# The store of a pass's output rows moves from GpSimd's queue to ScalarE's

## The edit

ScalarE issues the two small loads of `gate2_row` and, as the last thing in each pass, the store of `y_row`. GpSimd keeps the fetch alone, which so stands behind no store.

```diff
--- before.py
+++ after.py
@@ -509,20 +509,12 @@
             pool.wait_ge(tables_ready, 1)
             n_passes = pool.value_load(passes_i[0:1, 0:1], min_val=NE, max_val=MAX_PASSES)
 
-            pool.wait_ge(resid_ready, 2 * NT)
-            for h in range(2):
-                pool.dma_start(gate2_row[PT * h:PT * h + PT, :],
-                               mod_dram[:, 3 * D + h * CW:3 * D + (h + 1) * CW].broadcast_to([PT, CW])).then_inc(y_stored, 16)
             with pool.Fori(0, n_passes) as p:
                 p1, p2 = pool.snap(p + 1), pool.snap(p + 2)
-                first_slot = pool.value_load(ybase_i[0:1, bass.ds(p, 1)], min_val=0, max_val=SEQ * TOPK)
-                y_at = y_dram[bass.ds(first_slot, PT), :].rearrange("t (h d) -> h t d", h=2)
                 pool.wait_ge(xt_done, p1)
                 pool.wait_ge(ids_ready, p2)
                 pool.reg_add(last_row, half_rows, SEQ)
                 fetch_tokens()
-                pool.wait_ge(y_ready, p2)
-                pool.dma_start(y_at, y_row[:]).then_inc(y_stored, 16)
 
             pool.wait_ge(experts_over, 1)
             for n in range(NT):
@@ -727,14 +719,21 @@
             tokens_in(1)
             sc.wait_ge(tables_ready, 1)
             sc.wait_ge(resid_ready, 2 * NT)
+            for h in range(2):
+                sc.dma_start(gate2_row[PT * h:PT * h + PT, :],
+                               mod_dram[:, 3 * D + h * CW:3 * D + (h + 1) * CW].broadcast_to([PT, CW])).then_inc(y_stored, 16)
             n_passes = sc.value_load(passes_i[0:1, 0:1], min_val=NE, max_val=MAX_PASSES)
             with sc.Fori(0, n_passes) as p:
                 p1, p2 = sc.snap(p + 1), sc.snap(p + 2)
+                first_slot = sc.value_load(ybase_i[0:1, bass.ds(p, 1)], min_val=0, max_val=SEQ * TOPK)
+                y_at = y_dram[bass.ds(first_slot, PT), :].rearrange("t (h d) -> h t d", h=2)
                 for b in range(2):
                     sc.wait_ge(unit_used[UPC * b + UPC - 1], p1)
                     sigmoids(b, p1)
                     act_in(b, p1)
                 tokens_in(p2)
+                sc.wait_ge(y_ready, p2)
+                sc.dma_start(y_at, y_row[:]).then_inc(y_stored, 16)
 
             stored = sc.snap(n_passes * 16 + 32)
             sc.wait_ge(unit_used[UNITS - 1], n_passes)
```

## The program it belongs to

```python
logits = (xt @ router_w + router_b).astype(jnp.float32)
top_val, top_idx = lax.top_k(logits, TOP_K)              # 4 of 32
gates = jax.nn.softmax(top_val, axis=-1)
...
gu = xb @ w_gu[e] + b_gu[e]                              # 1024 -> 2048
x_glu = jnp.minimum(gu[:, 0::2], SWIGLU_LIMIT)
x_lin = jnp.clip(gu[:, 1::2], -SWIGLU_LIMIT, SWIGLU_LIMIT)
act = x_glu * jax.nn.sigmoid(SWIGLU_ALPHA * x_glu) * (x_lin + 1)
y = act @ w_dn[e] + b_dn[e]                              # 1024 -> 1024
...
out = jax.ops.segment_sum(ys, slot_tok)                  # back to tokens
x = x + gate2 * out
```

## The kernel as it stood

| | before |
|---|---|
| time, median of 3 | 1760.25 us (1759.38 to 1765.16) |
| the profiled execution | 1760.62 us, span 1759.0 us |
| busy: PE / DVE / ACT / POOL | 85% / 28% / 12% / 8% |
| DMA over the span | 488.97 MB, mean 278 GB/s |
| packet time, share of 16 engines: SyncE queue / GpSimd queue / ScalarE queue | 65.0% / 6.0% / 2.2% |
| chain that ended last | PE 36%, SyncE's queue 35%, DMA 9%, DVE 5% |
| in it, the issue of expert weights | 34% |

### Its profile

How to read it: one execution, slowest core, us unless ns; L and a number is a source line. 1 busy time by engine, 2 the same in 40 slices (tenths; PEclk the granted TensorE clock), 3 DMA queues, 4 the chain that set the end, 5 groups by cost and what they waited for, 6 DMA issues and landing times.

```text
span 1759.0 us, 19137 instructions
## 1 busy us (share of the span) xinstructions
PE 1487.0 (85%) x6866; PEld 583.3 (33%) x6867; DVE 498.4 (28%) x1042; ACT 214.2 (12%) x516; POOL 146.4 (8%) x167
## 2 busy tenths in 40 slices
PE   0899999967989789997789777799979899987970
PEld 0475545534323223332223222233323233322320
DVE  3555757565111112111112111122112112211216
ACT  1212324321000000000000000000000000000001
POOL 1000000040000000000000000000000000000003
PEclk9999998975999999999999999999999999999995
DMA  9415521512989988899989999983998880999106
GB/s 300 178 49 195 212 102 42 181 67 106 359 305 407 407 331 308 310 375 405 408 328 401 405 407 405 407 330 102 407 407 310 342 310 24 354 405 407 63 18 238
DMA packets 175319, 488.97 MB, mean 278 GB/s; under 512 B 46624, under 2 KB 49696, under 8 KB 175040
## 3 DMA queue, kind: packets, MB, share of 16 engines
q1 hardware_dynamic: 133568, 441.49, 65.0%
q0 software_dynamic: 32176, 34.29, 6.0%
q10 hardware_dynamic: 9552, 12.89, 2.2%
HBM read 471.67 MB, written 16.79 MB: 278 GB/s over the span
## 4 chain that ended last, share of the span: by engine, by line
PE 36%; SPq 35%; DMA 9%; DVE 5%; issue 3%; ACT 1%; POOLq 0%; POOL 0%; ACTq 0%; DVEq 0%
SPq L422 34%; PE bank L1398 16%; PE bank L1409 8%; DMA wring<-in_expert_w_down_dram 7%; PE bank L1311 3%; PE bank L1201 2%; DVE resid L1126 1%; DMA x_rows<-h_rows,ids 1%; PE bank L1230 1%; PE bank L1416 1%; PE bank L1287 1%; PE bank L1350 1%; PE bank L1254 1%; PE bank L1389 1%; PE bank L1459 1%
## 5 line engine op out<-in xcount | busy, mean ns | idle before, releaser
L1398 PE MATMUL bank<-wring,xT 128*64 128x512 f32 x3072 | 711.6, 600 | 101.2 <-DMA wring<-in_expert_w_gate_up_dram 101.0
L1398 PEld LDWEIGHTS bank<-wring,xT 128*64 128x64 f32 x3072 | 205.1, 137 | 546.2 <-issue 323.4
L1409 PE MATMUL bank<-wring,aT 128*64 128x512 f32 x1536 | 358.2, 599 | 32.2 <-DMA wring<-in_expert_w_down_dram 32.2
L1096 DVE TENSOR_SCALAR lin<-bank 128x256 f32<-128x256 f32 x96 | 40.8, 425 | 682.2 <-ACT sig L719 682.2
L1409 PEld LDWEIGHTS bank<-wring,aT 128*64 128x64 f32 x1536 | 102.4, 136 | 242.6 <-issue 185.1
L525 POOL DMA_DIRECT2D y_slots<-y_row x48 | 40.8, 851 | 1130.9 <-DVE y_row L1109 1069.1
L719 ACT ACTIVATE sig<-bank 128x256 f32<-128x256 f32 x96 | 36.9, 384 | 747.9 <-PE bank L1398 747.9
L1201 PE MATMUL bank<-hT,ring 128*128 128x512 f32 x208 | 95.1, 614 | 1.2 <-DVE hT L810 1.2
L724 ACT COPY aT<-bank 128x256 f32<-128x256 f32 x96 | 35.8, 372 | 417.5 <-PE bank L1416 417.5
L1109 DVE TENSOR_TENSOR y_row<-bank,gate_row 128x512 f32<-128x512 f32 x48 | 33.2, 692 | 176.1 <-PE bank L1409 176.1
L501 POOL DMA_INDIRECT x_rows<-h_rows,ids x49 | 53.6, 1094 | 95.6 <-DVE ids L998 50.8
(11 more groups left out here) (243 smaller groups left out, 944.3 us busy)
## 6 DMA issues: line engine op xcount, KB each, us to landing
wring<-in_expert_w_gate_up_dram SPq DMA_DIRECT2D x256, 1024.0 KB, 18.4
wring<-in_expert_w_down_dram SPq DMA_DIRECT2D x128, 1024.0 KB, 19.2
ring<-in_ada_w_dram SPq DMA_DIRECT2D x12, 2048.0 KB, 13.0
y_slots<-y_row POOLq DMA_DIRECT2D x48, 256.0 KB, 14.4
ring<-in_w_in_dram SPq DMA_DIRECT2D x2, 2048.0 KB, 8.2
ring<-in_w_out_dram SPq DMA_DIRECT2D x2, 2048.0 KB, 15.2
ring<-in_w_in_dram SPq DMA_DIRECT2D x3, 1024.0 KB, 8.7
x_in<-in_x_dram ACTq DMA_DIRECT2D x1, 2048.0 KB, 17.0
```

The lines of the kernel that those rows point to most:

```text
L1096: v.tensor_scalar(lin[:, b], gu[:, :, 1], 1.0 - LIMIT, 1.0 + LIMIT, ALU.max, ALU.min).then_inc(lin_ready[b], 1)
L1398: mm = t.matmul(bank[b][PT * c:PT * c + PT, :], xT[:, k % 4, k // 4, :], wring[:, place_of(UPC * b + q), kk, c * CW:(c + 1) * CW], start=F ...
L1409: mm = t.matmul(bank[2][PT * hf:PT * hf + PT, :], aT[:, b, m, c, :], wring[:, place_of(2 * UPC + q), kk, hf * CW:(hf + 1) * CW], start=(k ...
```

## Expected

DMA engines were taken to bound the kernel where weights stream. 1760 + 80 (thirteen fast slices) + 10 (slower slices) - 3 (end) gave about 1847 us, lowered to 1842 for headroom of the pair; range 1755 to 1890 us.

## Measured

Slower: a run takes 6.4% more time than it did.

| | before | after |
|---|---|---|
| time, median | 1762.7 us (1759.38 to 1770.2, 4 runs) | 1877.01 us (1871.31 to 1883.42, 4 runs) |
| ratio | | 1.0643, 95% interval 1.0584 to 1.0703 |
| the profiled execution | 1760.62 us, span 1759.0 us | 1883.42 us, span 1881.6 us |

What follows compares the result with a forecast made beforehand.

Steps and rivals of the forecast that it cites:

- Two engines on either queue: Store of y_row: its outermost dimension is the two halves, so two of sixteen DMA engines carry it on ScalarE's queue too.
- The same pair each time on ScalarE's queue, a moving one on GpSimd's: Stores across passes: ScalarE's queue always takes the same two engines, which limit streaming passes; GpSimd's pair changes between stores.
- 14% more on a streaming pass: Passes with weights streaming: the fixed pair carries 0.93 MB, 14% more, so 32 us become 36.5.
- the 5 us taken off for it: Whole kernel: headroom of the pair would lower the loss, so about 1847 us was stated as 1842.
- The size of the term: Loss in slices: 80 us from thirteen above 400 GB/s, perhaps 10 from those at 305 to 375 GB/s.
- the second term: Slices at 305 to 375 GB/s: they add some loss, perhaps 10 us.
- The end: Between the last y_row and the first gather, 10.8 us before: a quicker start saves perhaps 3 us.
- The other side of the forecast: Store spread over sixteen engines: last lands some 6 us sooner, passes lose nothing, 1753 us; faster by over 0.3% had 0.16.
- The step behind it: Streaming passes before the change: they reach full mean rate, so the pair must change from store to store.

## Looking back

### Why the prediction was right, and where it missed

The forecast was 1842 us, and 1877.01 us were measured, 1.0643 times the kernel before. The main cause is the one it named. The store's outermost dimension is 2, so it runs on two of the sixteen DMA engines; on ScalarE's queue it is always the same two. The weights keep all sixteen busy (a share of 1.03 while they stream), and a unit is complete when the slowest engine has its part, so that pair sets the pace of the weights. What shows it: with the store on ScalarE's queue but cut so that it runs on sixteen engines the kernel took 1738.66 us; with the store left on GpSimd's queue and a tiny second store of 14 engines behind each, which brings the choice back to the same pair, it took 1903.18 us; with the tiny store on 7 engines, so that the pair moves on, 1774.39 us. The kernel before, timed beside these, took 1767.56 us (1766.06 us beside the last).

**Two engines on either queue: right.** The store's 130 packets on ScalarE's queue, 128 pieces and 2 completions, show it, and a DMA share of 0.13 with 51 GB/s while the last store runs alone; on GpSimd's queue the share was 0.12 with 49 GB/s. As two stores of 64 rows it had 160 packets, 128 pieces and twice 16 completions. The Trainium skill (DMA: Bandwidth & Descriptors, "Why a DMA increments its semaphore by 16 and not by 1") states that the engines used are the largest number up to 16 that divides the outermost dimension of both sides, and that on a hardware queue, such as ScalarE's, only the engines used post a completion; with 2 completions for an outermost dimension of 2 and 16 for one of 64, this case agrees with both.

**The same pair each time on ScalarE's queue, a moving one on GpSimd's: right.** The Trainium skill (DMA: Bandwidth & Descriptors, "Why a DMA increments its semaphore by 16 and not by 1") gives the lowest-numbered engines for the first and a cursor that goes round for the second. The runs with 14 and 7 agree with a cursor that moves on by the number of engines used (1903.18 and 1774.39 us). Which two ScalarE's queue takes no run here shows; that they stay is read from the times: its streaming pass took 36.27 us, that of GpSimd's queue 31.74 us with the pair moving and 36.45 us with it brought back.

**14% more on a streaming pass: right.** Forecast were 0.93 MB on each of the pair against 0.82 MB in the mean, and 32 us becoming 36.5. The 13 streaming passes went from 31.74 to 36.27 us in the mean, 14.3%. The rate of the busiest engine is nearly the same throughout: 0.934 MB in 36.27 us is 25.7 GB/s; spread over sixteen, 0.819 MB in 31.97 us is 25.6; with half of the store on the pair, 0.877 MB in 33.97 us is 25.8. There was no headroom in the pair, and the 5 us taken off for it should have stayed.

**The size of the term: 90 us forecast, 112.7 us measured in the passes.** The forecast counted slices: thirteen above 400 GB/s at 14%, 80 us, and "perhaps 10" for those at 305 to 375. It is the second term that was mis-sized. With the growth of each pass laid evenly over the slices that it fills in the kernel before, the thirteen slices hold some 76 us of it and those at 305 to 375 some 35. Told by passes, the streaming ones lost 59 us, and two other kinds lost the rest. Seven passes are the first to wait for weights once the loading has started again after a pause, and they went from 31.0 to 35.8 us, 34 us in all. Ten run while weights load but had no wait before, 22.60 us; with the pair late they take 24.73 us, 21 us in all. So a slice average of 305 to 375 GB/s did not mean slack that swallows the lateness: for the most part it was a stretch at some 405 GB/s beside a pause, and that stretch paid too.

**The end: 3 us forecast, 2 us measured.** From the start of the last `y_row` to the first gather 11.45 us passed before and 9.5 us after. The two engines at some 50 GB/s set that time on either queue; spread over sixteen engines it was 4.6 us.

**The rest of the difference.** The profiled execution grew by 122.6 us: 112.7 in the passes, -2 at the end, and 11.6 ahead of the first store, where the granted clock was 0.87 in place of 0.90. This last part is not put down to the change, as that stretch took 459 to 475 us in the kernels here whichever queue had the store. The medians are 114 us apart, close to the first two parts alone.

**The other side of the forecast, 1753 us if ScalarE's queue spread the store.** It held that then nothing in the passes is lost, and took only the 6 us at the end as gained. Cut so that it does spread, the store gave 1738.66 us: 6.9 us at the end, and 22.5 us in the passes, of which the seven first to wait after a pause gave 27 us (31.0 to 27.1 us each) and the streaming ones gave back 6. The step behind it, that a moving pair costs nothing because streaming passes reach the full mean rate, holds only for passes in the middle of a run of loading. With a moving pair the lateness of one store seems to be paid once for each run of loading, and not once a pass: a pair that falls behind may catch up on its queued units while the next store burdens another pair. One store is 131 KB on an engine, 5.1 us at 25.6 GB/s, and 3.9 us a run were measured. In such a pass the kernel before moved 12.7 MB at a full share, the one with the spread store 11.1 MB: the DMA engines were no slower before, they were ahead on later units. That fits this account, and not one by which the small packets of GpSimd's two-engine store slow the engines down; but the account itself is argued, and no run tried it.

### What to carry to other kernels

Read the outermost dimension of both sides of a DMA before its queue: a store of 128 rows written as 2 x 64 used two engines of sixteen, and as two stores of 64 rows it used all of them. With the same bytes that gained 1.8 to 2.0% on either queue against the kernel before, and 7 to 8% against the changed one. Where other transfers wait for all sixteen engines, count the bytes of the busiest engine, not the mean: 131 KB of store where an even spread gives 16 KB, beside 786 KB of weights, made every streaming pass 14% longer. And size such a loss pass by pass, since slices that average a full-rate stretch with a pause hide passes that pay.

### What the runs showed that was not expected

- The queue that issues a transfer changes which DMA engines carry it. With two engines a store this made 1762.7 us into 1877.01 us; with sixteen the queues were alike, 1732.01 us on GpSimd's and 1738.66 us on ScalarE's, and the profile of the second is 12 us longer ahead of the first store.
- GpSimd's queue writes many small packets for a two-engine store. The page counts packets under 512 B for before, after, and GpSimd's store on sixteen engines:

```profile
DMA packets 175319, 488.97 MB, mean 278 GB/s; under 512 B 46624, under 2 KB 49696, under 8 KB 175040
```

```profile
DMA packets 156279, 488.79 MB, mean 260 GB/s; under 512 B 24448, under 2 KB 27520, under 8 KB 156000
```

```profile
DMA packets 154583, 488.80 MB, mean 282 GB/s; under 512 B 25888, under 2 KB 28960, under 8 KB 154304
```

Between the first two lie 22176, or 462 for each of 48 stores; cut into two stores of 64 rows GpSimd's queue adds only 1440 to the count of after, 30 a pass, as many as 32 completions are more than 2. No loss of time could be tied to the small packets.
- Holding the pair still on GpSimd's queue cost 26 us more than on ScalarE's (1903.18 against 1877.01 us by the medians; 20 us by the profiled executions), 16 us of it in ten passes that load weights and waited for none before the change. The granted clock was 1.00 in these passes in both. Whether the later fetch, the small packets or the tiny store does that was not separated.
